# Opening an encoder-block kernel with 64 products of a zeroed block in place of twelve transposes of the identity

### What does this kernel compute?

```python
def rms_norm(x, w):
    xf = x.astype(jnp.float32)
    y = xf * lax.rsqrt(jnp.mean(xf * xf, axis=-1, keepdims=True) + EPS)
    return (y * w.astype(jnp.float32)).astype(x.dtype)
...
        h = rms_norm(x, norm_mix_pre[l])
        z = h @ w_in[l]
        aq = z[..., :o_k].reshape(B, S, ATTN_HEADS, ATTN_HEAD_DIM)
...
        mix = jnp.concatenate([a, r], axis=-1) @ w_out[l]
        x = x + rms_norm(mix, norm_mix_post[l])
...
        xo = jnp.einsum('bhsm,bmhd->bshd', p, kv[:, :, 1]).reshape(B, S, D_MODEL) @ xa_wo[l]
        x = x + rms_norm(xo, norm_xa_post[l])
...
        gate, up = jnp.split(h @ ffn_w_gu[l], 2, axis=-1)
        f = (jax.nn.silu(gate) * up) @ ffn_w_down[l]
        x = x + rms_norm(f, norm_ffn_post[l])
    return x
```

### What does the change do?

The twelve transposes of the identity go. VectorE zeroes 1024 elements per partition of `t_lo`, a region that tile 0's low parts overwrite later. TensorE then, waiting for that memset alone, multiplies this block by itself 64 times into the bank that nobody reads, 128 weight columns by 512 moving columns each: sixteen times at one place, then three times at each of sixteen pairs of starts, with the operands moved by steps of 16 elements. Only then does it wait for the identity and turn tile 0.

```diff
-WARM_UP = 12
...
+        blank = t_lo[:, 0, 0:1024]
...
+            pe.wait_ge(set_up, 4)
+            for i in range(16):
+                nc.tensor.matmul(ps[:, 3, :], blank[:, 640:768], blank[:, 0:512], start=True, stop=True)
+            for a in range(4):
+                for b in range(4):
+                    for i in range(3):
+                        nc.tensor.matmul(ps[:, 3, :], blank[:, 640 + 16 * b:768 + 16 * b], blank[:, 16 * a:16 * a + 512],
+                                         start=True, stop=True)
             pe.wait_ge(ident_in, 16)
...
-            for i in range(WARM_UP):
-                transpose_to(3, i % 4 * P, ident[:, :])
             turn_x(0)
             first_piece(0)
...
             nc.vector.memset(one[:, :], 1.0).then_inc(set_up, 1)
+            nc.vector.memset(blank.bitcast(F32), 0.0).then_inc(set_up, 1)
```

### Where does the old version spend its time?

One profiled execution on the slowest core, in us unless ns is written; L12 is line 12 of the kernel. 1 busy time (PEld: TensorE's weight loads), 2 busy tenths in 40 slices (PEclk: granted clock), 3 DMA queues, 4 the chain that ended last, 5 costly groups with the idle time before them and its releaser, 6 DMA issues.

```text
span 1384.9 us, 18822 instructions
## 1 busy us (share of the span) xinstructions
PE 1364.0 (98%) x6644; PEld 1136.0 (82%) x6644; DVE 878.7 (63%) x1230; ACT 671.2 (48%) x1357; POOL 882.7 (64%) x624
## 2 busy tenths in 40 slices
PE   7999999999999999999999999999999999999998
PEld 7998888767988888888888788888888888878886
DVE  5799997787987788764278732233333334574878
ACT  6432233677686774354386433333333333534454
POOL 1697256335778976512355788777777773799653
PEclk9999999999999999999999999999999999999999
DMA  5676133332028554301535233333333225933354
GB/s 205 208 251 208 53 92 93 106 122 93 1 62 304 182 179 152 101 26 39 190 124 182 88 102 100 107 100 114 114 103 109 97 81 199 355 96 96 115 203 153
DMA packets 137756, 183.56 MB, mean 133 GB/s; under 512 B 10304, under 2 KB 82368, under 8 KB 137664
## 3 DMA queue, kind: packets, MB, share of 16 engines
q1 hardware_dynamic: 135360, 177.25, 38.7%
q10 hardware_dynamic: 2304, 5.13, 1.0%
HBM read 136.98 MB, written 45.35 MB: 132 GB/s over the span
## 4 chain that ended last, share of the span: by engine, by line
PE 80%; DVE 8%; ACT 4%; POOL 3%; issue 2%; DMA 2%; SPq 0%; DVEq 0%; ACTq 0%; POOLq 0%
PE ps L1407 23%; PE ps L1409 23%; PE ps L1408 23%; PE ps L1398 4%; PE ps L1921 2%; PE ps L1619 1%; PE ps L1581 1%; POOL w_lo L1276 1%; DMA raw<-in_xa_wkv_dram 1%; PE ps L1673 1%; ACT tables L2132 1%; DVE x L3807 1%; DMA raw<-o_sums 1%; DVE left_a L3751 1%; DVE yf L3800 1%
## 5 line engine op out<-in xcount | busy, mean ns | idle before, releaser
L1407 PE MATMUL ps<-w_hi,t_hi 128*128 128x512 f32 (+2 forms) x576 | 219.4, 381 | 2.2 <-DVE t_lo L3026 1.2
L1409 PE MATMUL ps<-w_hi,t_lo 128*128 128x512 f32 (+2 forms) x576 | 217.6, 378 | 0.0
L1408 PE MATMUL ps<-w_lo,t_hi 128*128 128x512 f32 (+2 forms) x576 | 217.4, 377 | 0.0
L1138 POOL TENSOR_TENSOR w_lo<-raw,w_hi 128x512 fp32r<-128x512 f32 (+1 forms) x52 | 82.9, 1601 | 95.6 <-ACT w_hi L2185 95.4
L1407 PEld LDWEIGHTS ps<-w_hi,t_hi 128*128 128x128 f32 x576 | 108.2, 188 | 20.3 <-DVE t_lo L3026 1.6
L1409 PEld LDWEIGHTS ps<-w_hi,t_lo 128*128 128x128 f32 x576 | 108.2, 188 | 17.7
L1408 PEld LDWEIGHTS ps<-w_lo,t_hi 128*128 128x128 f32 x576 | 108.3, 188 | 17.1
L1292 POOL TENSOR_TENSOR w_lo<-raw,w_hi 128x512 fp32r<-128x512 f32 x32 | 42.0, 1322 | 96.9 <-ACT w_hi L2663 96.9
L3709 DVE TENSOR_TENSOR ev<-ps,ev 128x512 f32<-128x512 f32 x21 | 14.5, 691 | 135.1 <-PE ps L1409 135.1
L2853 ACT ACTIVATE ev<-ps 128x512 f32<-128x512 f32 x63 | 37.4, 594 | 86.1 <-PE ps L1409 86.1
L2185 ACT ACTIVATE w_hi<-raw 128x512 fp32r<-128x512 f32 (+1 forms) x52 | 31.4, 616 | 97.1 <-PE ps L1409 96.8
(11 more groups left out here) (391 smaller groups left out, 4114.4 us busy)
## 6 DMA issues: line engine op xcount, KB each, us to landing
raw_a<-in_ffn_w_gu_dram SPq DMA_DIRECT2D x44, 256.0 KB, 3.2
raw_b<-in_ffn_w_gu_dram SPq DMA_DIRECT2D x44, 256.0 KB, 3.2
f_rows<-fs SPq DMA_DIRECT2D x44, 256.0 KB, 3.7
gain_b<-f_rows SPq DMA_DIRECT2D x39, 256.0 KB, 2.8
tables<-f_rows SPq DMA_DIRECT2D x38, 256.0 KB, 2.7
f_rows<-fa SPq DMA_DIRECT2D x33, 256.0 KB, 3.5
raw<-in_xa_wo_dram SPq DMA_DIRECT2D x32, 256.0 KB, 2.6
wd_rest<-in_ffn_w_down_dram SPq DMA_DIRECT2D x15, 512.0 KB, 7.3
```

Source lines behind the costliest of these rows:

```text
L1138: nc.gpsimd.tensor_tensor(w_lo[:, k, 0:width], raw[:, k, 0:width], w_hi[:, k, 0:width].bitcast(F32), ALU.subtract).then_inc(w_split, 1)
L1407: nc.tensor.matmul(out, a_hi, b_hi, start=start, stop=False, skip_group_check=onto)
L1408: nc.tensor.matmul(out, a_hi, b_lo, start=False, stop=False, skip_group_check=onto)
L1409: return nc.tensor.matmul(out, a_lo, b_hi, start=False, stop=stop, skip_group_check=onto)
```

### How fast was the old version?

| | |
|---|---|
| time, median of 2 runs | 1386.57 us (1385.53 to 1387.6) |
| span of the profiled execution | 1384.9 us |
| TensorE products (PE) busy | 1364.0 us (98%), 6644 instructions |
| weight loads (PEld) busy | 1136.0 us (82%) |
| VectorE, ScalarE, GpSimd busy | 878.7, 671.2, 882.7 us |
| chain that ended last: PE | 80% of the span |
| chain that ended last: VectorE, ScalarE, GpSimd, DMA | 8%, 4%, 3%, 2% |

### What was expected?

TensorE, busy 98% of the span, was taken as the bound. Tile 0's turning 10.4 us later, partly regained through faster turning and partly ready low parts, left about 9.7 us: 1396 us, range 1384 to 1402.

### What happened to the run time?

The edit cost 0.86% of the run time.

| | before | after |
|---|---|---|
| time, median of 2 runs | 1386.57 us | 1398.82 us (1398.29 to 1399.36) |
| ratio, 95% interval | | 1.0086 (1.0069 to 1.0102) |
| span of the profiled execution | 1384.9 us | 1396.4 us |

What follows compares the result with a forecast made beforehand.

Steps and rivals of the forecast that it cites:

- the twelve turnings of the identity: Kernel start: the twelve removed transposes, 2.42 us, were done while the first data arrive; their loss was given no price.
- half pace: Kernel start: TensorE begins slow, changing pace some 3.5 us after first work; about 8 zero products at 0.43 us.
- The sum: Opening: from near 2 us, 8 products at 0.43 and 56 at 0.22 us, some 16 us, end near 18 us.
- the price of one product at full pace: Zero products in the opening: one of 512 columns costs 10/46, about 0.22 us, at full speed.
- What stays of the delay: Tile 0 turned 10.4 us later; turning 0.6 us shorter, first weights' low parts partly ready; about 9.7 us stay.
- Nothing later gives it back: After the start: TensorE hardly stops from 17.74 us on, so no slack takes back the 9.7 us.
- The way to the other side: All 512-column products: sixteen places break a standing surplus, some 5% of 1364 us, ending near 1328 us; over 2% faster 0.17.
- The smaller possibility: Opening: zeroed operands don't bring full pace, all 64 products take 27 us, 1409 us, still within 2%; no separate chance.

### Why was the prediction right?

The forecast was 9.7 us more, 1396 us, between 1384 and 1402; measured were 12.25 us more, 1398.82 us. The cause is the one that it gave: the 64 zero products hold TensorE until 19.1 us, though the rows of tile 0 (the first 128 tokens) were scaled and ready at 8.1 us, and the start of this kernel is one chain behind the turning of tile 0. Three measurements bear it out. With the first sixteen products alone the kernel took 1387.10 us, 1.0003 (0.9994 to 1.0013) of the kernel before. With 112 products in place of 64 it took 1410.83 us. And the delay that the trace shows at tile 1's first product, 10.85 us, is found again at 350 us as 10.87 us.

**What was taken away was worth nothing on the path.** The prediction gave the twelve turnings of the identity no price, since they ran while the first data were still arriving. Right: without any opening work the kernel took 1387.49 us, 1.0004 (0.9995 to 1.0014) of the kernel before. The half pace of the first products then cost 0.8 us in the trace.

**The sum was a little short in two terms.** The 64 products were to end near 18 us (8 at 0.43 and 56 at 0.22 us from 2 us on make 17.8); turning began at 19.11 us. First, the price of one product at full pace was taken as 10/46, about 0.22 us, from a stretch of 10 us that counts 46 products. A product is drawn 0.39 us long and overlaps its neighbours, so such a count also holds those that reach in over the edges. The starts tell the true pace (TensorE of the kernel after, from 900 us):

```profile
899.74 0.39 PE L1409 MATMUL ps<-tok_t,ws 128*128 128x512 f32 x1
899.97 0.39 PE L1407 MATMUL ps<-tok_t,ws 128*128 128x512 f32 x1
900.20 0.39 PE L1408 MATMUL ps<-tok_t,ws 128*128 128x512 f32 x1
...
902.91 0.39 PE L1408 MATMUL ps<-t_lo,ws 128*128 128x512 f32 x1
```

Fourteen steps from 899.74 to 902.91 us make 0.226 us each (as many of the kernel before, 899.70 to 902.87 us, the same), and the zero products at the sixteen places took 11.11/48 = 0.231 us (8.00 to 19.11 us). That is 53 x 0.011 = 0.6 us of the shortfall, for the 53 products at full pace. Second, half pace lasted longer than the 3.5 us read from the kernel before: the first sixteen products took 5.93 us, which at 0.43 and 0.23 us makes 11 at half pace where 8 were forecast, 0.6 us more. The sixteen took 4.97 us when 112 products were run and 6.20 us when they were run alone, so this term scatters by over a microsecond from profile to profile, and no run here shows what sets it.

**What stays of the delay.** Of the delay of tile 0's turning 0.7 us were forecast to come back, since the turning itself now runs at full pace. It was turned 11.5 us later, tile 1's first product came 10.85 us later, so 0.65 us came back: the turning took 1.02 instead of 1.45 us, and TensorE then waited 0.35 instead of 0.55 us for tile 1's rows.

**Nothing later gives it back: right, with a remark.** The prediction had the delay stay as it is behind the start. Behind 360 us the two profiles part for a reason that was not foreseen. TensorE waits 2.2 us for a VectorE result for which it had waited 0.6 us, 1.6 us more (TensorE, first before and then after):

```profile
378.28 0.47 PE L1407 MATMUL ps<-w_hi,t_hi 128*128 128x512 f32 x1 [0.59 <-DVE t_lo L3310]
```

```profile
390.75 0.47 PE L1407 MATMUL ps<-w_hi,t_hi 128*128 128x512 f32 x1 [2.19 <-DVE t_lo L3317]
```

Its waits behind that add up to 3.5 us where they were 4.6, 1.1 us less; the largest of them, 1.71 us at 1229 us of the kernel before, gave way to two of 0.9 and 0.3 us. The shift of 10.87 us so becomes some 11.5 us at the end. The medians are 12.25 us apart; the 0.7 us between lie within the interval, which reaches from 9.6 to 14.1 us.

**The way to the other side did not come.** It was that the surplus of a 512-column product over 512/2.4 = 213 ns is a state of TensorE that trying sixteen places could break. The count in a stretch of 10 us is 46 before and after, and with all 64 products at one place the kernel took 1396.72 us, still 9.7 us more than the kernel before beside it. The Trainium skill ("TensorE: Matmul & The Clock Gate", section "Wait — 56ns, not 53.3ns?") gives 215.7 ns from start to start for products of 512 columns at full clock. The trace doesn't agree for these fp32r products, each behind its own weight load: 226 ns in the stretch shown above, 227 ns for the zero products at one place. At the sixteen places they took 231 ns, so trying them made no product faster. The smaller possibility, that zeroed operands wouldn't bring the full pace, did not come either: 9 products fall into 2 to 6 us and 19 into 8 to 12 us (kernel after; PE busy, x products, granted clock, DMA share, GB/s):

```profile
2.00:6.00 4.00, 3.93 (x9) 1.00 0.87 297
8.00:12.00 4.00, 4.00 (x19) 1.00 1.05 410
```

0.43 us for 512 columns is 1.2 GHz. The column of the granted clock shows 1.00 in both stretches, so in the opening it doesn't tell the two paces apart; the starts do.

### What carries over to other kernels?

Work that warms TensorE is free only until the first real operand is ready; each product behind that moment goes into the end time in full where the start is one chain (here 48 products and 12 us). So compare the end of the warm-up with the end of the instruction that makes the first operand, and first ask what a cold start costs: here 0.8 us, under the scatter of the runs. Read the pace of overlapping products from their starts, not from a count in a stretch.

### What did the runs show of the hardware that was not expected?

**Beginning 0.16 us later, VectorE took 2.2 us longer.** VectorE scales a row from two tensors while GpSimd multiplies two others. Both engines' rows around 363 us of the kernel before, and around 374 us of the kernel after:

```profile
362.55 0.75 DVE L3354 SCALAR_TENSOR_TENSOR z<-z,rstd,gain_b 128x512 f32<-128x512 f32 x1
362.75 2.76 POOL L1198 TENSOR_TENSOR rkT<-rqT,qtab 128x1024 f32<-128x1024 f32 x1 [1.18 <-PE ps L1641]
```

```profile
373.58 2.94 DVE L3361 SCALAR_TENSOR_TENSOR z<-z,rstd,gain_b 128x512 f32<-128x512 f32 x1
373.62 2.35 POOL L1198 TENSOR_TENSOR rkT<-rqT,qtab 128x1024 f32<-128x1024 f32 x1 [1.19 <-PE ps L1647]
```

Before, VectorE began 0.20 us ahead, took its 0.75 us, and GpSimd's multiply took 2.76 instead of 2.35 us. After, it began only 0.04 us ahead and took 2.94 us, till 0.5 us behind the end of GpSimd's multiply (375.97 us). The one stands while the other works. The Trainium skill ("SBUF — State Buffer", section "SBUF: two separate sides") says that the two engines share a pair of SBUF ports as an exclusive lock, and that whichever starts first has it for the whole instruction. These rows agree that one of them waits out the other; but in the second pair VectorE's record begins first and it is VectorE that waits, so by the records alone "first" doesn't decide. The same two outcomes stand in all six profiles, of the two kernels and four variants: with a lead of 0.20 us (the two without the memset) VectorE took 0.75 us, with one of 0.04 or 0.05 us (the four with it) 2.9 us. VectorE then has no idle time until the result that TensorE waits for at 390.75 us, and where the kernel before was idle for 0.50 us on the way that much is made up: this is the 1.6 us of additional waiting told above. Whether the memset sets it off was not tried; with the memset and sixteen products the whole kernel was not measurably slower (interval up to 0.13%, 1.8 us).

**The clock can fall behind a wait of 2.2 us.** In the profile with sixteen products TensorE had turned sixteen blocks until 377.79 us; the same wait for VectorE ended at 379.97 us, and TensorE then ran at half clock (PE busy, x products, granted clock, DMA share, GB/s):

```profile
378.00:380.00 2.00, 0.03 (x1) 0.96 0.00 0
380.00:383.00 3.00, 3.00 (x7) 0.50 0.00 0
383.00:386.00 3.00, 3.00 (x14) 0.96 0.00 0
```

7 products instead of 14 lie in 3 us, at 0.50 of full speed, 1.2 GHz. The same happened in the profile with 112 products (8 in 3 us, at 0.51); in the two with 64 the wait was as long, 2.2 us, and the clock stayed at 1.00. What makes the difference is open. Here the clock shows in its column, unlike in the opening.
